# Hybrid attention block: scores in three PSUM banks, dense units in two, values three tiles behind, with regrouped slabs and opening

## The edit

Scores rotate over banks 0, 1 and 5, the dense ring has banks 6 and 7, and a dense job waits for the eviction of job j-2. A tile's values come three items behind its scores. A head's transpose may be put just before the last value item of a later head. The columns of `lrux` and `gate` are regrouped, so that a slab holds two chunks of each. The opening has another order: all of `k` of group 1 follows `v`, and `lrux` alternates with `v` of group 1. In group 0 the last tap of the LRU's convolution moves to ScalarE, and its exps write to other buffers; the bias table's set-up and the first loads change places.

```diff
 def slab_key(kind, k):
+    if kind in ("lrux", "gate"):
+        return ("a", k // 2)
+def column(kind, k):
+    if kind in ("lrux", "gate"):
+        return k % 2 + (2 if kind == "gate" else 0)
+    return k % 4
...
     def opening(self):
         self.side("fill", 0, 36, dur=8.0)
         self.side("ns", "n1", 0, dur=0.9)
-        self.side("fill", 0, 12, dur=2.6)
-        for kind in ("k", "q", "v"):
+        self.side("fill", 0, 24, dur=2.7)
+        for kind, g in (("k", 0), ("q", 0), ("v", 0), ("k", 1)):
             for k in range(4):
-                self.unit(kind, 0, k, 0.0)
-                if kind == "v" and k == 1:
+                self.unit(kind, g, k, 1.0)
+                if kind == "v" and k == 2:
                     self.side("ns", "n1", 1, dur=0.9)
         for k in range(4):
-            self.unit("k", 1, k, 1.0)
-            self.unit("lrux", 0, k, 1.0)
-        for k in range(4):
-            self.unit("v", 1, k, 1.0)
-            if k == 2:
-                self.side("ns", "n1", 2, dur=0.9)
+            self.unit("lrux", 0, k, 0.6)
+            self.unit("v", 1, k, 0.6)
+        self.side("ns", "n1", 2, dur=0.9)
...
-            for n in range(nt + 2):
+            for n in range(nt + 3):
-                if n >= 2:
-                    s.append(("pv", g, h * nt + n - 2))
+                if n >= 3:
+                    s.append(("pv", g, h * nt + n - 3))
...
-            p0, p1 = fu["lrux", 0] + 2, fu["q", 1]
+            p0, p1 = fu["k", 1] + 2, fu["q", 1]
...
+                    if kind == "pv" and later and j == self.nj(g) - 1 and c == 1 and self.mix_free(g):
+                        self.put(later.pop(0)[1], 0.23)
...
-        bank = lambda j: banks[5 + j % 3]
+        bank = lambda j: banks[6 + j % 2]
+        score = lambda N: banks[(0, 1, 5)[N % 3]]
...
             def bank_free(j):
-                if j >= 3:
-                    e.wait_ge(SEM[ev[j - 3][0]], ev[j - 3][1])
-                    if ev[j - 3][0] == "a_q":
-                        e.wait_ge(SEM["v_q"], ev[j - 3][1])
+                if j >= 2:
+                    e.wait_ge(SEM[ev[j - 2][0]], ev[j - 2][1])
+                    if ev[j - 2][0] == "a_q":
+                        e.wait_ge(SEM["v_q"], ev[j - 2][1])
...
-                    if N >= 2:
-                        e.wait_ge(SEM["a_exp"], N - 1)
+                    if N >= 3:
+                        e.wait_ge(SEM["a_exp"], N - 2)
...
-                    e.matmul(banks[N % 2][:, 0:G - 128 * i0], lhsT=KT[:, sb, h, (j % 4) * 128:(j % 4) * 128 + 128],
+                    e.matmul(score(N)[:, 0:G - 128 * i0], lhsT=KT[:, sb, h, (j % 4) * 128:(j % 4) * 128 + 128],
...
+                    if g == 0:
+                        yield T["lrux", g, c] + 0.8
+                        e.activation(out=tL[:, 2 + c, 0:G], in_=bank(job["lrux", g, c])[:], func=AF.Identity,
+                                     scale=pv("lcw", c * 4 + 3, c * 4 + 4),
+                                     bias=pv("lcb", c, c + 1)).then_inc(SEM["a_lx"], 1)
...
```

More of the change, by code:

```diff
@@ L104, in slab_of @@
     return w.reshape(k, 128, w.shape[1]).transpose(1, 0, 2).reshape(128, -1)
-SL = {"lrux": 0, "gate": 1, "q": 2, "k": 3, "v": 4}
+SL = {"q": 2, "k": 3, "v": 4}
 PROJ = ("lrux", "gate", "q", "k", "v")
 def slab_key(kind, k):
+    if kind in ("lrux", "gate"):
+        return ("a", k // 2)
     if kind in SL:
@@ L305, in lay_out @@
             inside = item[0] in HALVED + ("dn", "dnh") and item[2][-1] > 0
-            while later and not inside and (later[0][0] <= self.t and self.mix_free(later[0][1][1])
+            crowded = item[0] == "dn" and item[2][-1] > 0 and self.items[-1][0] in ("ns", "tr")
+            while later and not inside and not (item[0] == "dn" and item[2][-1] > 0) and (later[0][0] <= self.t and self.mix_free(later[0][1][1])
                                             or item[0] == "wout" and item[1] == later[0][1][1]):
@@ L322, in not_before @@
             if kind == "k" and g < 3 and k == 0:
-                return T["ns", "n1", g] + 2.5 + 3.4 * part
+                return T["ns", "n1", g] + 2.5 + 4.9 * part
             if part:
@@ L392, in nth, with lx_done, taps_done @@
         return n_of[kind] - 1
+    def lx_done(g, c):
+        return 2 * c + 2 if g == 0 else 4 * g + c + 5
+    def taps_done(g, c):
+        return 3 * c + 3 if g == 0 else 16 * g - 4 + 4 * c + 4
     idx = {}
@@ L422, in build @@
             LX.append((g, k))
-            ev.append(("a_lx", len(LX)))
+            ev.append(("a_lx", lx_done(g, k)))
         elif kind == "gate":
@@ L503, in build @@
         if s["pre"]:
-            r = {"k": 0, "v": 1, "q": 2, "lrux": 3, "gate": 4}[kind]
+            r = {("a", 3): 0, ("a", 4): 1, ("a", 2): 2, ("a", 0): 3, ("a", 1): 4}[s["key"]]
         elif kind == "wout" and s["first"][1] == 0:
@@ L557, in build @@
         SEM = {}
-        for nm in ("s_job s_sc s_pv a_k a_lx a_gt a_th a_ns a_tr a_up a_sq a_n1 a_exp a_ge a_le a_hn a_set a_q a_m1 "
-                   "v_v v_q v_val v_res v_cv v_h v_fin v_na v_da v_lc v_xi v_ls v_bias v_hr v_hn v_ob v_set v_ms "
+        for nm in ("s_job s_sc s_pv a_k a_lx a_gt a_th a_ns a_tr a_up a_sq a_n1 a_exp a_ge a_le a_hn a_set a_q a_m1 a_bias "
+                   "v_v v_q v_val v_res v_cv v_h v_fin v_na v_da v_lc v_xi v_ls v_bias v_hr v_hn v_ob v_set v_far v_ms "
                    "p_set p_hi p_ho p_acc p_n1 p_lhi p_lho p_xcb p_mix s_prm s_bias s_stg s_hs s_hl").split():
@@ L641, in build @@
                 ACCP[it] = len(ACCP) + 1
-        T_SET = T["v", 0, 1] + 1.0
+        T_SET = T["k", 1, 2]
         def sq_t(g, d):
-            return T["ns", "n1", g] - (6.5, 12.0, 8.0)[g] + 0.75 * d
+            return T["ns", "n1", g] - (6.5, 7.0, 8.0)[g] + 0.75 * d
         def n1_t(g, d):
@@ L718, in pe @@
                     if kind != "v":
-                        mm4(n, k, j, hd, part, 8 * hn["n1", g] if kind == "k" and g < 3 and k == 0 else None)
+                        mm4(n, column(kind, k), j, hd, part, 8 * hn["n1", g] if kind == "k" and g < 3 and k == 0 else None)
                         continue
@@ L734, in pe @@
                             e.wait_ge(SEM["a_tr"], 4 * g + 4)
-                    mm4(n, k % 4, j, mixT if kind == "wout" else HT[0], part,
+                    mm4(n, column(kind, k), j, mixT if kind == "wout" else HT[0], part,
                         8 * hn["W", g] if kind == "upg" and k == 0 else None)
@@ L830, in setup, with bias_table @@
                              scale=1.0).then_inc(SEM["a_set"], 1)
+            def bias_table():
                 for h in range(4):
-                    yield T_SET + 3.0 + 0.1 * h
-                    e.wait_ge(SEM["v_set"], 15)
+                    yield T["v", 0, 3] + 0.1 * h
+                    e.wait_ge(SEM["v_far"], 1)
                     e.wait_ge(SEM["s_bias"], 16)
                     e.activation(out=pv("biasT", h * 256, h * 256 + 256), in_=pv("biasT", h * 256, h * 256 + 256),
-                                 func=AF.Identity, bias=smv("farn", h, h + 1), scale=1.0).then_inc(SEM["a_set"], 1)
+                                 func=AF.Identity, bias=smv("farn", h, h + 1), scale=1.0).then_inc(SEM["a_bias"], 1)
             def early_squares():
@@ L909, in upg_out @@
                     else:
-                        e.wait_ge(SEM["v_set"], 15)
+                        e.wait_ge(SEM["v_set"], 14)
+                        e.wait_ge(SEM["p_mix"], 4)
                     e.activation(out=tG[:, gb, 2:514], in_=bank(j)[:], func=AF.Copy).then_inc(SEM["a_up"], 1)
@@ L988, in exps @@
                         cols = G - 128 * i0
-                        e.activation(out=PT[:, N % 3, 0:cols], in_=banks[N % 2][:, 0:cols],
+                        e.activation(out=PT[:, N % 3, 0:cols], in_=score(N)[:, 0:cols],
                                      func=AF.Exp).then_inc(SEM["a_exp"], 1)
@@ L1009, in tanh_out @@
                     if (c, which) == (1, 1):
-                        e.wait_ge(SEM["v_lc"], 4 * (4 * g + 3) + 4)
+                        e.wait_ge(SEM["v_lc"], taps_done(g, 3))
                         if (g, 3) in LHO:
@@ L1056, in lru_exps @@
                         b0 = T["bd", g, (3, 1)] + 1.6 + lru_step(g) * c
-                        thr, la = THR[c], LA[c]
+                        thr, la = THR[c], la_of(g, c)
                         yield b0
                         e.wait_ge(SEM["a_th"], 2 * i + 2)
-                        if c == 0:
+                        if c == (3 if g == 0 else 0):
                             e.wait_ge(SEM["v_xi"], 4 * g + 4)
-                        else:
+                        elif g > 0:
                             e.wait_ge(SEM["v_ls"], 3 * i - 1)
-                        e.activation(out=tL[:, la, 0:G], in_=tL[:, thr, 0:G], func=AF.Exp, scale=smv("cneg", c, c + 1),
+                        e.activation(out=la, in_=tL[:, thr, 0:G], func=AF.Exp, scale=smv("cneg", c, c + 1),
```

(59 more changed lines are left out.)

## The computation

```python
h = rms_norm(x, norm1_g);  proj = h @ w_in            # x: (16, 2048, 1024) f32
lru_x, lru_gate, q, k, v = split(proj, 5)             # 512 columns each
out_a = gelu(lru_gate) * rg_lru(causal_dwconv(lru_x, width 4))   # block-diagonal gates, scan
out_b = rms_norm((softmax1 - lam * softmax2) @ v) * (1 - lambda_init)   # 4 heads, T5 bias, block-causal
x = x + concat(out_a, out_b) @ w_out
h = rms_norm(x, norm2_g);  gate, val = split(h @ w_up, 2)        # 3072 columns each
x = x + (gelu(causal_dwconv(gate, width 3)) * val) @ w_down
return rms_norm(x, final_norm_g)
```

## Where the time went without the edit

| | before |
|---|---|
| time, median of 3 runs | 1869.07 us (1866.45 to 1869.56) |
| profiled execution: its own time; span of its slowest core | 1875.25 us; 1872.7 us |
| spans of the eight cores | 1844.7 to 1872.7 us |
| busy: TensorE, VectorE, ScalarE, GpSimd | 1737.8, 1107.7, 1078.4, 413.7 us |
| TensorE's share of the span | 93% |
| chain that ended last: TensorE, VectorE, DMA, issue, ScalarE | 63, 10, 9, 9, 7% |

### One profiled run, no edit

One profiled execution on the slowest core, in us unless ns is written; L12 is line 12 of the kernel. 1 busy time (PEld: TensorE's weight loads), 2 busy tenths in 40 slices (PEclk: granted clock), 3 DMA queues, 4 the chain that ended last, 5 costly groups with the idle time before them and its releaser, 6 DMA issues.

```text
span 1872.7 us, 34499 instructions; the slowest of 8 cores (1844.7 to 1872.7 us)
## 1 busy us (share of the span) xinstructions
PE 1737.8 (93%) x9626; PEld 852.8 (46%) x9626; DVE 1107.7 (59%) x2233; ACT 1078.4 (58%) x1854; POOL 413.7 (22%) x606
## 2 busy tenths in 40 slices
PE   7778889998999999999899999999999999999997
PEld 4333444444435544444344544445453554544445
DVE  3864757356672466645776477724777247663653
ACT  3455747457674576833674456744867458662641
POOL 1012111233311322114221213113431022113210
PEclk8988999999999999999999999999999999999999
DMA  9852498887977453437634363533534335324643
GB/s 191 220 104 55 90 177 139 122 157 215 216 210 174 115 185 114 157 126 174 225 136 163 130 207 131 174 114 119 186 139 165 105 105 181 136 96 152 202 141 129
DMA packets 65765, 284.56 MB, mean 152 GB/s; under 512 B 5424, under 2 KB 7600, under 8 KB 47792
## 3 DMA queue, kind: packets, MB, share of 16 engines
q1 hardware_dynamic: 43072, 237.80, 37.9%
q0 software_dynamic: 22512, 44.57, 17.1%
HBM read 282.87 MB, written 44.04 MB: 175 GB/s over the span
## 4 chain that ended last, share of the span: by engine, by line
PE 63%; DVE 10%; DMA 9%; issue 9%; ACT 7%; POOL 1%; DVEq 0%; ACTq 0%; SPq 0%; POOLq 0%
PE pb L665 32%; PE pb L747 16%; DMA ring<-wa 6%; PE pb L803 5%; PE pb L788 4%; PE pb L722 3%; DMA xp<-x 2%; ACT PT L989 1%; DMA out<-xp 1%; ACT aT L1033 1%; PE pb L700 1%; DVE H L1182 1%; DVE tG L1250 1%; DVE aT L1264 1%; DVE pb L1377 1%
## 5 line engine op out<-in xcount | busy, mean ns | idle before, releaser
L665 PE MATMUL pb<-H,ring 128*128 128x512 bf16 x4000 | 952.5, 383 | 55.1 <-DMA ring<-wa 19.0
L665 PEld LDWEIGHTS pb<-H,ring 128*128 128x128 bf16 x4000 | 384.4, 98 | 505.1 <-issue 112.9
L989 ACT ACTIVATE PT<-pb 128x512 bf16<-128x512 f32 (+3 forms) x640 | 339.6, 534 | 390.9 <-DVE pb L1377 261.7
L747 PE MATMUL pb<-aT,ring 128*128 128x512 bf16 x1464 | 349.0, 379 | 2.1 <-DVE xp L1292 2.1
L803 PE MATMUL pb<-Va,PT 128*128 128x129 bf16 x2176 | 229.6, 221 | 43.0 <-ACT PT L989 41.3
L803 PEld LDWEIGHTS pb<-Va,PT 128*128 128x128 bf16 x2176 | 171.1, 98 | 202.1 <-issue 81.2
L788 PE MATMUL pb<-qz,KT 128*128 128x512 bf16 (+3 forms) x640 | 224.3, 351 | 0.0
L1292 DVE TENSOR_TENSOR xp<-pb,xp 128x512 f32<-128x512 f32 x125 | 85.9, 690 | 231.5 <-PE pb L747 161.8
L1497 POOL TENSOR_TENSOR tN<-tN 128x512 f32<-128x512 f32 x105 | 134.3, 1279 | 378.1 <-ACT tN L973 377.3
L747 PEld LDWEIGHTS pb<-aT,ring 128*128 128x128 bf16 x1464 | 141.6, 98 | 146.6 <-issue 3.6
L1377 DVE TENSOR_TENSOR pb<-pb,prm 128x256 f32<-128x256 f32 (+1 forms) x304 | 114.6, 379 | 144.3 <-PE pb L788 143.8
(11 more groups left out here) (110 smaller groups left out, 1454.0 us busy)
## 6 DMA issues: line engine op xcount, KB each, us to landing
ring<-wa SPq DMA_DIRECT2D x118, 1024.0 KB, 5.4
ring<-wd SPq DMA_DIRECT2D x46, 768.0 KB, 4.2
xp<-x SPq DMA_DIRECT2D x60, 512.0 KB, 8.3
ring<-wa POOLq DMA_DIRECT2D x25, 1024.0 KB, 12.8
wa<-ring SPq DMA_DIRECT2D x17, 1024.0 KB, 10.5
out<-xp SPq DMA_DIRECT2D x28, 512.0 KB, 6.3
ring<-wd POOLq DMA_DIRECT2D x18, 768.0 KB, 8.9
wd<-ring SPq DMA_DIRECT2D x8, 768.0 KB, 8.0
```

What stands on the lines that cost most here:

```text
L665: last = e.matmul(bank(j)[:], lhsT=slab(n)[:, kk * 512 + c * 128:kk * 512 + (c + 1) * 128], rhs=rhs[:, kk, :], start=(kk == 0), stop=(kk = ...
L747: last = e.matmul(bank(j)[:], lhsT=slab(n)[:, kk * 128:(kk + 1) * 128], rhs=aT[:, kk, :], start=(kk == 0), stop=(kk == 23))
L989: e.activation(out=PT[:, N % 3, 0:cols], in_=banks[N % 2][:, 0:cols], func=AF.Exp).then_inc(SEM["a_exp"], 1)
```

## Timing with the edit

Change in run time: +4.5%.

| | before | after |
|---|---|---|
| time, median of 3 runs | 1869.07 us | 1951.88 us (1949.89 to 1952.68) |
| ratio to before, 95% interval | | 1.0448 [1.0427, 1.0468] |
| span of the slowest core | 1872.7 us | 1950.3 us |
| TensorE busy | 1737.8 us (93%) | 1756.3 us (90%) |

The change made the kernel 4.5% slower, about 83 us, where 17 us were forecast and 1908 us was the upper end of the range.

A forecast was written before the change was run, and what follows sets the result against it. TensorE, busy for 93% of the span, was taken to bound the kernel, so its idle time counts. The terms -25 - 6 + 28 + 15 + 6 gave +18 us, 1887 us; the forecast was 1886 us, range 1858 to 1908.

The forecast's parts named there:

- 31 us of gains: TensorE's waits of values for their exp, 25 us off, and the opening's new order, 6 us off.
- 49 us of losses from the ring: Dense ring of two: 28 us where `val` alternates with `bd`, 15 us for `upg` evictions, 6 us for short jobs.
- the price of the ring of two: Dense jobs waiting for evictions with two banks: 28 us in the `val` stage, 15 us for `upg`, 6 us for short jobs.
- the discount: `val` stage: at most 47 us of bank waits counted as 28 us, because part of the stage is idle already.
- The strongest rival: `val` stage paced by ScalarE's gelu and tanh, bank wait replacing idle time: ends near 1853 us; chance of faster 0.24.
- 15 for `upg` units: Two ScalarE evictions in a row, exps between, one dense unit as cover: the 9.3 us wait grows some 15 us.
- 6 for short jobs: Transposes and norm sums in the dense ring, a full unit on each side: perhaps 6 us added.
- The terms on the other side: The gains: 25 us off for the values' waits for their exp, 6 us off for the opening's new order.
- the shorter waits of the values: Attention: one more tile of distance shortens the values' 41.3 us of waits for their exp, 25 us off.
- The opening, with the new slabs: Opening, which waits 3.6 us for its V weights: its new order was given 6 us off.

## Afterwards

### Why the prediction was wrong

**The main cause is the dense ring of two banks.** All dense jobs pass through this ring of PSUM banks, and a job waits for the eviction of the job two places ahead. With the scores in two banks in both, the kernel took 1841.2 us with three dense banks and 1963.8 us with two: 123 us. Against that stand the gains of the change, about 39 us: 17 us for weight slabs, opening and transposes, 14 us for values three tiles behind, some 8 us (not well resolved) for the third score bank. The balance is +84 us, and 83 us were measured. These steps lead one after another from the kernel before to the changed one, so their sum has to close; what shows the cause is the single step of 123 us.

**The direction and the mechanism were right, the size of the loss was not.** The forecast set 31 us of gains against 49 us of losses from the ring. The gains came out near that, at 39 us; the loss was two and a half times as large. The step that failed is the price of the ring of two, in both of its parts: inside the stage where `val` units alternate with `bd` jobs, and, by more, outside it.

**Inside the stage the discount failed.** In each of seven windows, eight `val` units (eight matmuls each, evicted by VectorE) alternate with eight `bd` jobs (one matmul each). The prediction counted 56 pairs at 0.84 us, 47 us at most, and took 28 us because part of the stage is idle already. The seven stages went from 116.1 to 165.6 us, +49.5 us. A pair went from about 1.95 us (1.73 us for eight pipelined matmuls and 0.22 us for the `bd`) to 2.90 us, so it costs 0.95 us, not 0.84: the prediction moved the next unit's start to the end of the eviction, and the unit starts 0.15 us later than that (at 777.79 in the changed kernel's timeline, where the eviction ends at 777.64). The granted clock, which the prediction did not name, adds to it: about 42 us would be lost at a clock of 1.00 (an estimate from the four stages that had it), and some 8 us come from the three stages where it fell to between 0.87 and 0.93. On the other cores of the same run the seven stages took 160 to 164 us. So the old idle time took off a few us at most, not 19.

**The strongest rival was refuted.** It said that ScalarE's gelu and tanh pace that stage, so that the bank wait would replace idle time. With the `bd` jobs alone moved to other banks the seven stages took 107.6 us, less than before the change, and the kernel 1892.2 us in place of 1951.9.

**Outside the stage the price was too small by more: 21 us were set, 15 for `upg` units and 6 for short jobs, and about 60 us were lost.** An `upg` unit is evicted by two ScalarE instructions; the short jobs are transposes and norm sums. The changed kernel took 111 us longer than the same kernel with three dense and two score banks, and 49 of them lie in the stages. With the `bd` jobs out of the ring of two it still took 51 us longer, although its stages were 9 us shorter (107.6 against 116.9). Both put some 60 us outside, with the gain of the third score bank already taken off. What the runs show in place of the 21 us is this. The wait for `upg` evictions rose from 9.3 to 33.3 us, 24 in place of 15. Freeing the bank after the first of the two evictions gave only some 4 to 8 us; that the rest comes from what stands in ScalarE's queue and from short jobs in the ring fits the timeline, and was not tested by itself. A further 24.8 us are waits for `val` evictions away from the `bd` jobs (72.7 us in all, 47.9 of them in the seven stages), which the prediction did not name. The longest, 2.2 us, are of this kind; in the changed kernel's timeline (start us, us):

```profile
554.18 0.67 DVE L1308 TENSOR_TENSOR aT<-pb,aT 128x512 bf16<-128x512 f32 x1
...
556.21 0.55 DVE L1443 TENSOR_TENSOR tO<-pb,sm 128x384 f32<-128x384 f32 x1
...
556.67 0.34 DVE L1448 TENSOR_SCALAR tO<-pb,sm 128x128 f32<-128x128 f32 x1
...
557.11 1.12 DVE L1454 SCALAR_TENSOR_TENSOR tO<-pb,sm,tO 128x128 f32<-128x128 f32 x4
558.16 1.28 DVE L1308 TENSOR_TENSOR aT<-pb,aT 128x512 bf16<-128x512 f32 x2
...
559.09 6.93 PE L683 MATMUL pb<-H,ring 128*128 128x512 bf16 x24 [2.21 <-DVE aT L1308]
```

The normalisation of a finished attention head sits in VectorE's queue between two evictions, which start 4 us apart. A ring of three lets TensorE work a unit further while that passes: with three dense banks the longest wait for a `val` eviction was 1.4 us.

**A term was left out: TensorE's own work gets longer.** Between the change and the same kernel with three dense and two score banks, TensorE's busy time differs by 26.7 us (1756.3 against 1729.6) for the same 9650 matmuls; with 83.5 us more of named waits (185.3 us in 200 waits against 101.8 us in 112) this makes the 110 us between their spans. Part of the busy time is the pipeline's refill: a `val` unit reads 1.89 us in its row, but where no wait follows, the next matmul starts 0.16 us before that end. If each of the 88 further waits loses this overlap, that is about 14 us, an estimate. The Trainium skill, "TensorE: Matmul & The Clock Gate", Part 2 (step 5, NX overlap) describes the same: the drain of one matmul is hidden by the next, and one that stands alone cannot hide it. The rows agree, 379 ns for one alone and (1.89 - 0.379) / 7 = 0.216 us for each in a stream. Some 6 us more are the granted clock: in the three stages where it fell TensorE was busy for 17.5 to 18.6 us, in two others of the same make for 15.8 us. The last 7 us or so are not explained.

**The terms on the other side were about right in sum.** 25 us were given to the shorter waits of the values, whose wait did fall by 33.7 us; alone the third tile of distance brought 14 us and the third score bank some 8. Notably the distance pays without a third score bank. The opening, with the new slabs, was given 6 us and brought 17, together with the new places of the transposes. Some of that may be TensorE's granted clock: from 120 to 200 us of the span it was 0.84 in the kernel before and 0.96 in the changed one. The runs do not separate it.

### What to carry to other kernels

In a ring of n banks a job waits until the job n places ahead of it has been evicted. The ring hides an eviction behind the n-1 jobs in between, so look at the shortest job in the ring, not the mean one: where a 0.22 us job lies between two long units, a ring of two leaves a 0.69 us eviction in the open. Before a bank is taken from a ring, list the places where short jobs enter it and where the evicting engine has several us of other work queued; give short jobs banks of their own (here 60 us came back), or keep the third. The Trainium skill, "Perfetto Trace Analysis", section Matmuls, advises to rotate independent matmul groups through PSUM banks so that an evacuation overlaps the next group's matmuls; the runs here agree, and show that with jobs of mixed length two banks do not do it (1963.8 against 1841.2 us).

### What the runs showed of the hardware

The granted clock of TensorE fell where the ring of two left it waiting. In the seven stages of alternating `val` and `bd`, on the slowest core of each run, it was 1.00 in all with three dense banks (the kernel before, and the changed kernel with that ring put back) and with the `bd` jobs in banks of their own. In the changed kernel, in the kernel before with the banks and the distance alone, and in the changed kernel with two score banks, which all keep `bd` in a ring of two, it was between 0.87 and 0.93 in three or four of the seven. At a clock of 1.00 TensorE stood idle for 1.6 us of a stage before the change (17.1 us) and for 7.4 us of the same stage after it (23.2 us). The rows show that the two go together; that the waits bring the clock down was not tested by itself.

A bank can be held by a table load. In the changed kernel a norm's sum between gelu and tanh is evicted by a logarithm that first loads its table, and TensorE stands still behind it twice (start us, us, idle before):

```profile
781.97 1.28 ACT L950 ACT_TABLE_LOAD   x1 [1.30 <-PE pb L718]
...
783.27 0.69 ACT L950 ACTIVATE tN<-pb,sm 128x512 f32<-128x512 f32 x1
...
784.21 0.38 PE L786 MATMUL pb<-xcb,bdw 128*128 128x512 bf16 x1 [0.59 <-ACT tN L950]
...
786.36 1.89 PE L683 MATMUL pb<-H,ring 128*128 128x512 bf16 x8 [1.77 <-DVE aT L1308]
```

The eviction's 0.69 us became 783.27 + 0.69 - 781.97 = 1.99 us with the load; the `bd` behind waited 0.59 us, and the next `val` 1.77 us for the eviction of the one before it, which VectorE had begun only after a multiply of the norm that waited for the same result. With three dense banks the same `bd` came without a stop and the `val` after it 0.3 us late.
